# How the sink enters the row maximum of the sliding-window attention

**Profile.** One profiled execution on the slowest core, in us unless ns is written; L12 is line 12 of the kernel. 1 busy time (PEld: TensorE's weight loads), 2 busy tenths in 40 slices (PEclk: granted clock), 3 DMA queues, 4 the chain that ended last, 5 costly groups with the idle time before them and its releaser, 6 DMA issues.

```text
span 552.4 us, 10552 instructions
## 1 busy us (share of the span) xinstructions
PE 530.1 (96%) x3808; PEld 486.5 (88%) x3808; DVE 325.5 (59%) x1001; ACT 262.7 (48%) x601; POOL 143.8 (26%) x151
## 2 busy tenths in 40 slices
PE   4989899999999999999999998999999999999994
PEld 3989899999999988888888787898988888989883
DVE  3688861286885134535544578776666666575633
ACT  4242340311010035656656589676757665766630
POOL 0030323542130010222211222142515141341415
PEclk9999999999999999999999999999999999999998
DMA  8934020512020001111101164002020202020021
GB/s 268 320 132 124 2 77 1 169 62 77 1 77 1 1 1 40 39 39 39 34 7 38 55 221 183 1 2 77 1 77 1 77 2 78 1 77 1 2 78 76
DMA packets 28787, 35.37 MB, mean 64 GB/s; under 512 B 3520, under 2 KB 22464, under 8 KB 28736
## 3 DMA queue, kind: packets, MB, share of 16 engines
q1 hardware_dynamic: 28736, 34.69, 19.2%
HBM read 30.49 MB, written 4.19 MB: 63 GB/s over the span
## 4 chain that ended last, share of the span: by engine, by line
PE 92%; DVE 4%; DMA 1%; ACT 1%; issue 1%; SPq 0%; POOLq 0%; POOL 0%; DVEq 0%; ACTq 0%
PE long_ps L733 15%; PE o_ps L700 12%; PE wide L572 10%; PE wide L574 10%; PE wide L573 10%; PE narrow L682 7%; PE long_ps L632 5%; PE long_ps L634 5%; PE long_ps L633 5%; PE wide L671 4%; PE wide L670 3%; PE narrow L646 2%; PE long_ps L549 2%; DMA rows<-in_x 1%; PE narrow L710 1%; PE narrow L589 1%
## 5 line engine op out<-in xcount | busy, mean ns | idle before, releaser
L572 PE MATMUL wide<-w_hi,x_hi 128*128 128x256 f32 x448 | 126.4, 282 | 0.0
L573 PE MATMUL wide<-w_lo,x_hi 128*128 128x256 f32 x448 | 124.7, 278 | 0.0
L574 PE MATMUL wide<-w_hi,x_lo 128*128 128x256 f32 x448 | 124.7, 278 | 0.0
L572 PEld LDWEIGHTS wide<-w_hi,x_hi 128*128 128x128 f32 x448 | 85.2, 190 | 0.0
L573 PEld LDWEIGHTS wide<-w_lo,x_hi 128*128 128x128 f32 x448 | 85.1, 190 | 0.0
L574 PEld LDWEIGHTS wide<-w_hi,x_lo 128*128 128x128 f32 x448 | 85.0, 190 | 0.0
L1028 DVE SCALAR_TENSOR_TENSOR q_lo<-narrow,q_hi 128x256 fp32r<-128x256 f32 x80 | 29.4, 368 | 81.2 <-ACT q_hi L832 81.2
L1152 POOL TENSOR_TENSOR w_lo<-w_raw,w_hi 128x1024 fp32r<-128x1024 f32 x16 | 38.6, 2437 | 101.0 <-ACT w_hi L773 101.0
L832 ACT ACTIVATE q_hi<-narrow 128x256 fp32r<-128x256 f32 x80 | 26.7, 333 | 75.0 <-PE narrow L646 74.5
L862 ACT ACTIVATE prob_t<-narrow 128x512 f32<-128x512 f32 (+3 forms) x96 | 49.0, 528 | 19.8 <-PE narrow L682 19.4
L1167 POOL COPY q<-qo 128x256 f32<-128x256 f32 x80 | 29.1, 384 | 92.2 <-PE narrow L646 58.2
(11 more groups left out here) (118 smaller groups left out, 1161.1 us busy)
## 6 DMA issues: line engine op xcount, KB each, us to landing
w_raw<-in_w_in SPq DMA_DIRECT2D x14, 512.0 KB, 5.1
rows<-in_x SPq DMA_DIRECT2D x16, 256.0 KB, 6.8
g_raw<-in_w_in SPq DMA_DIRECT2D x8, 512.0 KB, 3.9
wo_raw<-in_w_out SPq DMA_DIRECT2D x8, 512.0 KB, 3.9
res<-in_x SPq DMA_DIRECT2D x8, 512.0 KB, 3.4
out<-res SPq DMA_DIRECT2D x7, 512.0 KB, 2.6
w_raw<-in_w_mem SPq DMA_DIRECT2D x4, 512.0 KB, 4.2
rows<-in_mem SPq DMA_DIRECT2D x4, 256.0 KB, 3.0
```

What stands on the lines that cost most here:

```text
L572: pe.matmul(dst, t_hi[:, k, cols], w_hi[s][:, k, :], start=(k == 0), stop=False)
L573: pe.matmul(dst, t_hi[:, k, cols], w_lo[s][:, k, :], start=False, stop=False)
L574: mm = pe.matmul(dst, t_lo[:, k, cols], w_hi[s][:, k, :], start=False, stop=(k == KT - 1))
```

**Timings so far.**

| | before |
|---|---|
| time, median of 3 runs (lowest to highest) | 554.15 us (553.69 to 554.62) |
| the profiled execution's own time | 554.15 us |
| its span in the profile | 552.4 us |
| TensorE matmul (PE) busy | 530.1 us (96%) |
| VectorE (DVE) busy | 325.5 us (59%) |
| ScalarE (ACT) busy | 262.7 us (48%) |
| GpSimd (POOL) busy | 143.8 us (26%) |
| PE busy between 196 and 300 us | 104.00 us of 104.00 |
| PE busy between 400 and 512 us | 111.73 us of 112.00 |

**Reference program.**

```python
def banded_causal_attention(q, k, v, max_dist, sinks=None):
    ...
    s = jnp.where(mask[None, :, None, None], s, -jnp.inf)
    m = s.max(axis=-1)
    if sinks is not None:
        sink = sinks.astype(jnp.float32).reshape(Hkv, G)[None, None, :, :, None]
        m = jnp.maximum(m, sink)
    p = jnp.exp(s - m[..., None])
    denom = p.sum(axis=-1)
    if sinks is not None:
        denom = denom + jnp.exp(sink - m)
    o = jnp.einsum('nbhgqk,nbkhd->nbqhgd', (p / denom[..., None]).astype(v.dtype), vv)
...
x = layer_norm(DEEPNORM_ALPHA * x + y, ln_gain[l], ln_bias[l]).astype(x.dtype)
```

**Patch.** The sink leaves the reduction. Before, each pair of heads had its own slots in two small arrays, max_sink and nb_sink, with the sink copied beside the maximum, and two reductions over pairs of neighbouring columns gave -max(maximum, sink) and sink - max. Now the masked pass writes its maximum to mx, one scalar_tensor_tensor forms min(-maximum, -sink) in nb, and one tensor_tensor subtracts -sink from it. The setup has one negation in place of two copies, and the exponential takes its bias from nb for all kinds of unit.

```diff
-        sink_row = small("sink_row", HA)
+        sink_row, neg_sink = small("sink_row", HA), small("neg_sink", HA)
         mx = small("mx", 2, 2)
-        max_sink, nb_sink = small("max_sink", HA // 2, 2, 2), small("nb_sink", HA // 2, 2, 2)
...
-                    shift = nb_sink[:, h0 // 2, hh, 0:1] if kind == "a" else nb[:, r, hh:hh + 1]
-                    e = act.activation(prob[s][:, cols], src, ACT.Exp, bias=shift)
+                    e = act.activation(prob[s][:, cols], src, ACT.Exp, bias=nb[:, r, hh:hh + 1])
...
-            act.wait_ge(negated, 3)
+            act.wait_ge(negated, 2)
...
-            for pair in (max_sink, nb_sink):
-                dve.tensor_copy(pair[:, :, :, 1], sink_row[:, :].rearrange("p (j h) -> p j h", h=2))\
-                   .then_inc(negated, 1)
+            dve.tensor_scalar(neg_sink[:, :], sink_row[:, :], -1.0, None, ALU.mult).then_inc(negated, 1)
...
-                                                           ALU.max, max_sink[:, h0 // 2, hh, 0:1])
+                                                           ALU.max, mx[:, s, hh:hh + 1])
...
-                    j = h0 // 2
-                    dve.tensor_reduce(nb_sink[:, j, :, 0], max_sink[:, j, :, :], AX.X, ALU.max, negate=True)\
+                    ns = neg_sink[:, h0:h0 + 2]
+                    dve.scalar_tensor_tensor(nb[:, r, :], mx[:, s, :], -1.0, ns, ALU.mult, ALU.min)\
                        .then_inc(neg_max, 1)
                     dve.wait_ge(neg_max, u + 1)
-                    dve.tensor_reduce(gap[:, r, :], nb_sink[:, j, :, :], AX.X, ALU.add).then_inc(sink_gap_ready, 1)
+                    dve.tensor_tensor(gap[:, r, :], nb[:, r, :], ns, ALU.subtract).then_inc(sink_gap_ready, 1)
...
-            dve.wait_ge(negated, 3)
+            dve.wait_ge(negated, 2)
```

More of the change, by code:

```diff
@@ L835, in unit_exp @@
             def unit_exp(u):
-                kind, _, h0, heads, nk = UNITS[u]
+                kind, _, _, heads, nk = UNITS[u]
                 s, r = u % 2, u % 4
```

**After the run.** The edit cost 0.86% of the run time.

The changed kernel took 559.17 us (median of 6 runs, 558.17 to 559.33) against 554.26 us for the kernel before (6 runs beside it, 553.69 to 554.62): a ratio of 1.0086, 95% interval 1.0073 to 1.0099. It is 4.9 us slower. Its profiled execution took 558.93 us, with a span of 557.1 us.

The account below looks back on a forecast made before the run. TensorE was taken as the bound. VectorE loses 0.48 us over 32 units plus 0.16 us in setup, 0.64 us together, nearly none on the path: 554.1 us against 554.15 us, range 553.4 to 554.9 us.

Parts of the forecast that it names:

- the duration of the new operation: VectorE, branch A: scalar_tensor_tensor expected at 150 ns and tensor_tensor at 149 ns, in place of two reductions of 157 ns each.
- the unit gets 15 ns shorter: VectorE, each of 32 branch A units: 7 + 8 = 15 ns saved, 0.48 us over all units.
- what lies on the path: Of the 0.64 us leaving VectorE, nearly nothing was to shorten the run; even all of it would be 0.12%.
- TensorE's 1.8 us of waits for this chain: TensorE waited 1.4 us for the probabilities and 0.4 us for the attention output; an earlier maximum moves two by nanoseconds.
- TensorE bounds the kernel: Where the change acts, TensorE sets the time: the chain that ended last is 92% PE and 4% DVE.
- the setup and the count of waits: Two setup copies of 164 ns become one small operation, about 0.16 us saved once; waits within a unit stay unchanged.
- the second operation, the gap: VectorE, each unit: 8 ns shorter, not between the scores and the exponential; it still waits for the first operation.
- The stated way to a slower kernel: Fused operation takes twice 157 ns, adding 32 x 0.31 = 10 us; a sixth surfaces: 555.8 us. Slower by over 0.2%: chance 0.06.

**Why the prediction was wrong.**

**The main cause.** The change replaced a reduction, which reads one tensor, by a scalar_tensor_tensor that reads two tensors from SBUF, and put it ahead of the exponential. Eight of its 32 executions fell into a long GpSimd operation and were held until that operation ended, for 0.97 to 2.32 us in place of 0.16 us; the exponential and TensorE's transposes waited behind them. With the new maximum alone the kernel took 558.33 us against 553.70 us before; with the same operation reading its maxima from PSUM it took 554.09 us, although eight of the 32 again fell into a GpSimd operation of 2.4 us, and the whole change with that one operand moved took 554.03 us against 553.37 us.

The Trainium skill states the mechanism on its page "SBUF — State Buffer", section "Who interferes with whom": a VectorE instruction with two SBUF inputs takes its second input through a read interface that it shares with GpSimd, it contends with a GpSimd instruction that reads SBUF, whoever starts first keeps the shared ports for the whole instruction, and a tensor_reduce never contends on this chip. The traces here agree: the eight held operations end 0.01 to 0.02 us after GpSimd's, and no reduction of line 1066 or 1069 lasted over 159 ns, though ten of each began while a GpSimd operation ran.

**The step that failed: the duration of the new operation.** The prediction took 150 ns from a scalar_tensor_tensor of the same size and 149 ns from a tensor_tensor, and concluded that the unit gets 15 ns shorter. The typical duration was nearly right, but even it had the wrong sign: both new operations took 161 ns at the median, 4 ns longer than the 157 ns of a reduction. What was missed is that a duration on VectorE also depends on which operands lie in SBUF and on what GpSimd does at that moment. The two rows could not show it: the tensor_tensor reads one of its inputs from PSUM, and the eight small scalar_tensor_tensor of the layer norm took 148 to 159 ns each, so none was held. The mean of 32 new operations was 483 ns, 10.4 us more on VectorE than the reduction (15.5 against 5.0 us, up to rounding).

Other rows of the kernel before did show it. Two products on VectorE, one right behind the other and of the same shapes, both read two tensors in SBUF:

```profile
L986 DVE TENSOR_TENSOR rot_sin<-h_sb,rope x40: 216/284/2484, 17.5 to 174.2; 128x128 f32<-128x128 f32 x32, 128x64 f32<-128x64 f32 x8
```

```profile
L987 DVE TENSOR_TENSOR rot_sin<-h_sb,rope x40: 213/283/286, 17.6 to 174.4; 128x128 f32<-128x128 f32 x32, 128x64 f32<-128x64 f32 x8
```

Four of the first last 2.46 to 2.48 us, and each ends 0.15 us after a long GpSimd operation; the mean of its 128x128 form is 558 ns against 283 ns for the second. So the kernel already had held operations of this kind, where the prediction took one duration for all places.

**The second step that failed: what lies on the path.** The prediction read TensorE's 1.8 us of waits for this chain as "nearly nothing" of it lying on the path. A sum of waits says how much time was lost, not how much more delay the chain could take. In the three units that were held after 360 us, the exponential had been done 0.20 to 0.43 us before TensorE needed it (in one of them done at 453.18 us, used at 453.38 us), so that holds of 0.97 to 1.23 us made all that follows 0.70 to 1.27 us later (the largest delay has a second hold behind it, told at the end). In the gate stage there was more room (done at 222.06 + 0.70 = 222.76 us, used at 224.38 us: 1.6 us), and five holds of 1.13 to 2.32 us made it 0.93 us later together.

**What was right.** That TensorE bounds the kernel (busy 95% of the span after the change); that the setup and the count of waits don't matter (both are those of the change in the 554.03 us above); and that the second operation, the gap, has no effect on the time. It was held up to 2.1 us when it was changed alone, and the kernel took 553.80 us against 553.70 us. The stated way to a slower kernel, twice the duration in all 32 places and a sixth of it surfacing, named the right place, VectorE's new operation ahead of the exponential, but neither the mechanism nor the size. Its 10 us count the whole of the doubled durations; what doubling adds is 32 x 0.157 = 5.0 us, a sixth of which gives 555.0 us and not the stated 555.8 us, and 559.17 us were measured. What happened was fourteen times the duration in the worst place, and little or none in 24 of 32 (0.30 us at most there).

**What stays open.** The profile of the changed kernel also lost 1.4 us to a fall of TensorE's clock near 335 us, after an idle time that the kernel before has as well. Its mean granted clock was 0.993 to 0.994 in all seven of its executions on record, and 0.996 in the profile before. With the new maximum alone the clock did not fall there in the profiled execution, which took 557.99 us against 553.70 us before, so the fall isn't needed for the loss; TensorE even idled longer there, 1.46 us between 332 and 336 us. Two of the other three executions of that kernel had a mean clock as low as the changed kernel's (0.994 and 0.993) at 559.01 and 558.07 us. In the profiles the fall came in the changed kernel and in the one with GpSimd's normalisation cut short, in none of the other four; what decides it was not found, and neither was its share of the 4.9 us.

**What to carry to other kernels.**

Before a reduction on VectorE is replaced by an operation with two tensors, ask where its inputs lie and what GpSimd runs at that time; if both are in SBUF, even a small operation can last nearly as long as GpSimd's (here two columns took 2.32 us beside a GpSimd operation of 2.40 us). Look at the greatest duration of a group beside its mean. Keep such an operation off the chain to the exponential, leave one input in PSUM where it comes from there anyhow, or use a reduction over neighbouring columns.

**What the runs showed of the hardware that was not expected.**

- A hold can hand on another. At 398 us, when the held maximum ended, the gap slipped in between GpSimd's two operations, and VectorE's next operation, a scaling of 512 columns with one tensor in SBUF, ran into the second of them. It took 2.61 us, and TensorE waited 0.61 us for what stood behind it:

```profile
398.99 0.16 DVE L1065 TENSOR_TENSOR gap<-nb,neg_sink 128x2 f32<-128x2 f32 x1
...
399.02 2.37 POOL L1188 TENSOR_TENSOR res<-res,bias 128x1024 f32<-128x1024 f32 x1
399.07 2.61 DVE L1132 TENSOR_SCALAR qo<-qo,rms 128x512 f32<-128x512 f32 x1
...
402.16 0.63 PE L709 MATMUL narrow<-ident,qo 128*128 128x128 f32 x4 [0.61 <-DVE q_lo L1024]
```

- Reading a single tensor does not keep every VectorE operation free, as it kept the reductions. This scaling of 512 columns ran eight times in the kernel before, for 0.47 to 1.42 us; the five that lasted 0.97 us or more, the one of this unit among them, each ended 0.28 to 0.29 us after a GpSimd operation.

- Maxima written to PSUM are hardly slower to use: the read of the accumulator took 0.14 us in place of 0.08 us, and the scalar_tensor_tensor that reads them 160 ns.
